# Attention stage of a two-layer hybrid backbone: the order of the four query sweeps, and the places of the side work

### Which function is being tuned?

```python
def _attend(q, k, v):                       # 8 query heads, 4 key/value heads, 64 wide
    ...
        s = jnp.einsum('bqhgd,bkhd->bhgqk', qi, k, preferred_element_type=jnp.float32) * scale
        p = jax.nn.softmax(s, axis=-1).astype(v.dtype)
        return jnp.einsum('bhgqk,bkhd->bqhgd', p, v)

def _layer(x, mod, pos, ctx, ...):          # ctx is None for prompts; latents also read cached keys
    h = _rmsnorm(x, norm1_g) * (1 + scale1) + shift1
    z = h @ w_in
    ...
    attn = _attend(qa, keys, vals)
    hm, st_f, st_b = _mlstm_bidir(qm, km, vm, gm, st_fw, st_bw)     # gates: li, log_sigmoid(lf)
    ...
    fo = _fourier(fu)                       # Re(FFT2) over positions and channels
    merged = g_a * (attn @ w_pa) + g_m * (hm @ w_pm) + g_f * (fo @ w_pf)
    x = x + gate1 * (merged @ w_out)
    x = x + gate2 * ((jax.nn.silu(fg) * fv) @ w_ffn_out)
```

### What was edited?

The two latent sweeps come first, as sweeps 0 and 1, and the two prompts become sweeps 2 and 3. The eight one-unit items so move from units 0 to 7 to units 80 to 87, and the latent items from 8 to 87 to 0 to 79. The transposes follow their sweeps: `tr` 2 and 3 at units 46 and 49, `tr` 4 and 5 at 80 and 82, `tr` 0 at 85, and `tr` 1 alone behind the last unit, where `tr` 4 and 5 stood. All gate pieces but one move eight units ahead (the one at 54 goes to 47, seven ahead), and so does ScalarE's part of them, from unit 23 to unit 15. Of the fills, `u` and `ab` 0 to 7 keep their units, `ab` 8 to 11 come one ahead, the first `ada` goes from 17 to 22, and the others are one to six units later or (in layer 1) at other units of the same stretch.

```diff
-SWEEPS = [(0, 0, 2, 0, 256), (256, 256, 2, 2, 256), (512, 512, 10, 4, 512), (1024, 512, 10, 4, 512)]
+SWEEPS = [(512, 512, 10, 4, 512), (1024, 512, 10, 4, 512), (0, 0, 2, 0, 256), (256, 256, 2, 2, 256)]
+
+TR_SWEEP = (2, 3, 0, 0, 1, 1)
+SWEEP_TR = (3, 5, 0, 1)
...
 FILL_A = [(n, "u", n) for n in range(6)] + [
-    (6, "ab", 0), (7, "ab", 1), (7, "tr", 0), (8, "ab", 2), (9, "ab", 3), (10, "ab", 4), (11, "ab", 5), (11, "tr", 1),
-    (13, "ab", 6), (14, "d256", 0), (15, "ab", 7), (16, "d256", 1), (17, "ada", 4), (18, "ab", 8), (19, "ab", 9), (20, "ab", 10),
-    (21, "ab", 11), (24, "d1k", 0), (27, "d1k", 1), (30, "d1k", 2), (33, "ny", 0), (37, "d1k", 3)]
-FILL_E = [(NU, "tr", 4), (NU, "tr", 5)]
-FILL = [FILL_A + [(41, "ada", 5), (47, "ada", 6), (51, "tr", 2), (53, "tr", 3), (57, "ada", 7), (62, "ada", 8), (67, "ada", 9),
-                  (77, "ada", 10)] + FILL_E,
-        FILL_A + [(47, "ada", 5), (51, "tr", 2), (53, "tr", 3), (57, "ada", 6), (67, "ada", 7), (77, "ada", 8)] + FILL_E]
+    (6, "ab", 0), (7, "ab", 1), (8, "ab", 2), (9, "ab", 3), (10, "ab", 4), (11, "ab", 5), (13, "ab", 6), (14, "d256", 0),
+    (15, "ab", 7), (16, "d256", 1), (17, "ab", 8), (18, "ab", 9), (19, "ab", 10), (20, "ab", 11), (22, "ada", 4),
+    (25, "d1k", 0), (29, "d1k", 1), (32, "d1k", 2), (35, "ny", 0), (39, "d1k", 3)]
+FILL_Z = [(80, "tr", 4), (82, "tr", 5), (85, "tr", 0)]
+FILL_E = [(NU, "tr", 1)]
+FILL = [FILL_A + [(43, "ada", 5), (46, "tr", 2), (49, "tr", 3), (53, "ada", 6), (59, "ada", 7), (64, "ada", 8), (69, "ada", 9),
+                  (79, "ada", 10)] + FILL_Z + FILL_E,
+        FILL_A + [(46, "tr", 2), (49, "tr", 3), (53, "ada", 5), (59, "ada", 6), (69, "ada", 7), (79, "ada", 8)] + FILL_Z + FILL_E]
...
-GATE_AT = {u: n for n, u in enumerate((9, 12, 14, 19, 29, 32, 34, 39, 42, 44, 49, 52, 54, 59, 62, 64, 69, 72))}
+GATE_AT = {u: n for n, u in enumerate((1, 4, 6, 11, 21, 24, 26, 31, 34, 36, 41, 44, 47, 51, 54, 56, 61, 64))}
...
-                sw = (0, 1, 2, 2, 3, 3)[n]
+                sw = TR_SWEEP[n]
...
-        fill("tr", 4)
-        fill("tr", 5)
+        fill("tr", 1)
...
-            if u == 23:
+            if u == 15:
...
-                dve.wait_ge(self.x_ps, FILLS[l]["tr", sw - 2][1])
+                dve.wait_ge(self.x_ps, FILLS[l]["tr", SWEEP_TR[sw - 2]][1])
...
-        taken("tr", 4)
-        taken("tr", 5)
+        taken("tr", 1)
```

### Where does the old version spend its time?

How to read it: one execution, slowest core, us unless ns; L and a number is a source line. 1 busy time by engine, 2 the same in 40 slices (tenths; PEclk the granted TensorE clock), 3 DMA queues, 4 the chain that set the end, 5 groups by cost and what they waited for, 6 DMA issues and landing times.

```text
span 1896.0 us, 29602 instructions; the slowest of 8 cores (1886.4 to 1896.0 us)
## 1 busy us (share of the span) xinstructions
PE 1697.7 (90%) x10808; PEld 844.1 (45%) x10808; DVE 791.7 (42%) x1183; ACT 691.5 (36%) x1038; POOL 363.8 (19%) x411
## 2 busy tenths in 40 slices
PE   5498778779999999999987878877999999999999
PEld 4153335644444444444434334554444444444454
DVE  1566564554444521221136756656444452221111
ACT  3535567332223611111144456943222361111111
POOL 2164111531111010100005710244111101000000
PEclk9698898879999999999998889988999999999999
DMA  9930549657536053344544034652763605334461
GB/s 217 205 68 17 80 64 130 82 79 160 72 37 86 1 67 45 45 46 42 58 59 154 9 62 68 96 80 33 170 77 34 89 1 67 45 45 46 60 96 56
DMA packets 226108, 139.61 MB, mean 74 GB/s; under 512 B 103472, under 2 KB 209840, under 8 KB 225968
## 3 DMA queue, kind: packets, MB, share of 16 engines
q0 software_dynamic: 190000, 95.33, 40.9%
q1 hardware_dynamic: 35968, 42.38, 7.3%
HBM read 211.52 MB, written 21.50 MB: 123 GB/s over the span
## 4 chain that ended last, share of the span: by engine, by line
PE 72%; DVE 8%; ACT 7%; issue 5%; DMA 3%; POOL 2%; another core or an unknown queue 1%; ACTq 1%; DVEq 0%; SPq 0%; POOLq 0%
PE bank L1248 24%; PE bank L1187 13%; PE bank L1264 12%; PE bank L1196 4%; PE bank L1217 4%; ACT PT_u L1432 3%; DMA adab_u<-w_ada 2%; PE bank L919 2%; PE bank L933 2%; PE bank L1147 1%; DVE cvb_u L1710 1%; PE bank L954 1%; PE bank L842 1%; PE bank L982 1%; PE bank L798 1%
## 5 line engine op out<-in xcount | busy, mean ns | idle before, releaser
L1248 PE MATMUL bank<-hT_u,wb_u 128*128 128x512 bf16 x2112 | 456.2, 379 | 0.0
L1248 PEld LDWEIGHTS bank<-hT_u,wb_u 128*128 128x128 bf16 x2112 | 206.5, 98 | 249.2 <-issue 0.8
L1187 PE MATMUL bank<-hT_u,wb_u 128*128 128x512 bf16 x1152 | 260.5, 383 | 4.1 <-DVEq L1570 4.1
L2037 DVE TENSOR_TENSOR hid_u<-bank,fsl_u 128x512 bf16<-128x512 f32 x132 | 90.9, 691 | 348.4 <-ACT fsl_u L1548 348.4
L1264 PE MATMUL bank<-hid_u,wb_u 128*128 128x512 bf16 x1056 | 235.4, 379 | 0.0
L1548 ACT ACTIVATE fsl_u<-bank 128x512 bf16<-128x512 f32 x132 | 78.6, 597 | 354.8 <-PE bank L1248 354.0
L1432 ACT ACTIVATE PT_u<-bank 128x1024 bf16<-128x1024 f32 x176 | 168.5, 1034 | 60.7 <-PE bank L919 59.9
L1528 ACT ACTIVATE sg_u<-bank 128x512 f32<-128x512 f32 x144 | 86.0, 598 | 259.0 <-PE bank L1187 259.0
L1187 PEld LDWEIGHTS bank<-hT_u,wb_u 128*128 128x128 bf16 x1152 | 113.6, 99 | 142.9 <-issue 9.9
L1264 PEld LDWEIGHTS bank<-hid_u,wb_u 128*128 128x128 bf16 x1056 | 103.4, 98 | 119.6
L609 POOL DMA_DIRECT2D wb_u<-w_f x44 | 38.5, 888 | 435.0 <-PE bank L1248 357.1
(11 more groups left out here) (202 smaller groups left out, 2136.9 us busy)
## 6 DMA issues: line engine op xcount, KB each, us to landing
wb_u<-w_f POOLq DMA_DIRECT2D x44, 512.0 KB, 7.6
wb_u<-w_ada POOLq DMA_DIRECT2D x20, 1024.0 KB, 12.0
xs<-xT_u SPq DMA_DIRECT2D x6, 2048.0 KB, 26.3
wb_u<-w_in POOLq DMA_DIRECT2D x48, 256.0 KB, 5.5
xT_u<-xs SPq DMA_DIRECT2D x6, 2048.0 KB, 18.6
wb_u<-w_f POOLq DMA_DIRECT2D x16, 704.0 KB, 7.9
xtmp_u<-xin SPq DMA_DIRECT2D x12, 512.0 KB, 8.9
wb_u<-w_in POOLq DMA_DIRECT2D x6, 1024.0 KB, 39.8
```

What stands on the lines that cost most here:

```text
L1187: mm = pe.matmul(banks[(6 * i + gi) % 8][:], lhsT=gv[:, k, gi * 128:(gi + 1) * 128], rhs=self.hT[:, k, tok], start=(k == 0), stop=(k == 7))
L1248: mm = pe.matmul(banks[(2 * i + gv) % 8][:], lhsT=wv[:, k, c0:c0 + 128], rhs=self.hT[:, k, tok], start=(k == 0), stop=(k == 7))
L2037: dve.tensor_tensor(out=self.hid[:, j, nt * 512:(nt + 1) * 512], in0=self.banks[(2 * i + 1) % 8][:], in1=self.fsl[i % 2][:], op=ALU.mult). ...
```

### What were the times without the change?

| | us |
|---|---|
| median of the timed runs | 1901.35 |
| fastest of them | 1896.97 |
| profiled execution, its own time | 1897.58 |
| its span, slowest core | 1896.0 |
| spans of the eight cores | 1886.4 to 1896.0 |
| PE busy in the span | 1697.7 (90%) |
| DVE busy | 791.7 (42%) |
| ACT busy | 691.5 (36%) |

### Faster or slower?

Change in run time: +0.55%.

The kernel after takes 1908.96 us (median; 1906.23 to 1910.23), against 1898.3 us for the kernel before (median of four runs; 1900.25 us with all six): a ratio of 1.0055, 95% interval 1.0045 to 1.0065. In some runs the chip is in a slower state, some per cent above the others (two of the six before, 2003.64 and 2033.24 us), and these runs are left out of every comparison here. The change costs 10.7 us by these medians, and about 10.4 us by the profiled spans (medians of the eight cores, 1892.0 and 1902.5 us).

The account below looks back on a forecast made before the run. TensorE was taken to pace the attention stage's first third, ScalarE its end (one exponential every 0.93 us). Per layer 3.6 us cost less 3.6 us saved gave nothing: from 1897 to 1901 us, 1899 us expected, range 1888 to 1909.

Parts of the forecast that it names:

- forecast of no change: Attention stage, both layers: same work in another order, 3.6 us cost less 3.6 us saved; within 2% chance 0.97.
- the chain would cost 3.6 us per layer at the end: Attention stage's end: little work hides the one-unit items' normalisation, so eight follow at 1.38 instead of 0.93 us.
- the same amount would be saved: Each layer: moved transposes, a shorter tail and fewer early waits for normalised rows save 3.6 us.
- one transpose fill less behind the last unit: Tail behind the last unit: one transpose fill instead of two, 0.9 us less of 3.0 us.
- the moved transposes and the early waits: Two transposes leave TensorE's stretch for chain gaps, 1.9 us; early waits for normalised rows shrink about 0.8 us, each layer.
- the stall behind the zeroing of the gate buffers: TensorE's 3.5 us wait for VectorE moves from a modulation fill to the fourth `ab`, about as long.
- The suspicion that the shifted gate pieces are the loss: Attention stage: rival theory in the experiments, loss from gate pieces and fills at other units, not the end chain; no chance given.

### Why the forecast of no change was wrong

The kernel became 0.55% slower (1908.96 against 1898.3 us; ratio 1.0055, interval 1.0045 to 1.0065), where the forecast saw costs and savings cancel, 3.6 against 3.6 us in each layer. The time lies inside the forecast's range, 1888 to 1909 us, by 0.04 us, and that is luck: the cost came, a fifth larger than forecast, and of the savings nothing was left at the stage's end.

The main cause is the chain of the eight one-unit prompt items at the end of the attention stage. Each of them fills the value banks, waits for VectorE's reciprocal and normalisation, and only then lets the next one begin, so they follow each other every 1.4 us, where latent units at that place follow every 0.93 us, paced by ScalarE. From the exponential of unit 80 to the last normalised row the stage takes 13.7 and 13.6 us in the two layers, against 9.1 us before: 9.1 us of the 10.4 us by which the spans grew. Letting the items use the two banks in turns, with nothing else touched, brings that stretch to 11.6 and 10.3 us and the kernel to 1.0014 of the time before; on cores that kept the full clock the stretch goes from 13.4 to 13.6 us down to 10.0 to 10.7 us. The same items at the start of the stage cost nothing that can be found: there TensorE's projections run beside the chain, and the first eight units take 18.4 us with prompt items and 18.3 us with latent ones (layer 0).

Point by point:

- That the chain would cost 3.6 us per layer at the end (eight items at 1.38 instead of 0.93 us) was right in kind and a fifth too low: the stretch grew by 4.5 us. At the full clock the steps are 1.36 to 1.54 us and the stretch grows by 4.3 to 4.5 us. On 12 of the 16 cores and layers the granted clock was lower for part of the chain, and steps at 1.2 GHz take 1.56 us and more. Of the three transpose copies that VectorE has beside the chain on core 0 in layer 0, only one lengthens its step (1.54 us), so the transposes put there were mostly hidden.
- That the same amount would be saved failed, and this is the step that turned the result. One part of it, 0.9 us per layer for one transpose fill less behind the last unit, never showed: from the last normalised row to the mLSTM core's first weights it is 8.6 us before and after in layer 0, 7.9 and 8.5 us in layer 1. The price was taken from a row at the lower clock, sixteen transposes in 1.87 us. At the full clock the same sixteen take 1.05 us, and eight 0.61 us. After the change the eight run at the lower clock on 12 of the 16 cores and layers, behind the waits of the chain, and take 1.01 us there, nearly as long as sixteen at the full clock. With the two banks in turns seven of the eight cores ran them in 0.61 us in layer 1. In layer 1 the 24 transposes that open the next stage moreover took 2.72 us on all cores after the change, while three of eight cores ran them in 1.50 us before it.
- The other part, 2.7 us per layer from the moved transposes and the early waits, was earned and lost again. At unit 32 the new kernel is ahead by 2.0 and 2.7 us; by unit 68 nothing is left.
- In layer 1 it is lost to a queue. A gate piece went from unit 59 to unit 51, and a modulation fill from unit 47 to unit 53, so the piece now comes first. GpSimd issues a later weight load only when that fill has freed its buffer, and the copy that the gate piece needs stands behind that load in GpSimd's queue. VectorE so waited 6.1 us for a copy of 1.5 us, the normalisation behind it came late, TensorE waited 3.2 us, and behind that wait the granted clock was 0.51 for 6 us, nearly all at 1.2 GHz. Putting the fill at unit 44 removed these waits, and unit 80 came 2.1 us sooner, 2.8 us ahead of the kernel before, which is what the forecast had counted on. The forecast looked at TensorE and VectorE and did not read GpSimd's order.
- In layer 0 it is lost, as far as the traces tell, to pauses of TensorE behind no wait that the profile shows (3.3 us at one modulation fill). Those over 1.2 us come to 3.8 us per core after the change and 0.9 us before it. With the new order of the sweeps but the gate pieces and fills, the transposes apart, at their old units they come to 0.2 us, and unit 80 is reached at 110.0 us instead of 111.3 us. The kernels with the new places of the fills have 2.0 to 3.8 us, those with the old places 0.2 to 1.3 us. So the pauses come with the new places; they also differ by core and run, and their share in the measured difference is open.
- That the stall behind the zeroing of the gate buffers would come once and not twice was right: 4.1 us at the fourth `ab` fill, where it had been 3.5 us at a modulation fill.
- The suspicion that the shifted gate pieces are the loss has a true core. With the gate pieces alone moved and the prompt items still first, the kernel took 1.0070 of the time before: 6.2 and 6.5 us are lost by unit 80, about half of it where gate pieces now stand right ahead of the ends of latent items (behind 5.11 us of scans TensorE waits 2.42 us). But the changed kernel comes out even there. With the order of the sweeps alone changed, it took 1.0088, all of it lost at the end; the first 80 units were 0.5 and 1.0 us ahead. Neither half is better than both together, though 1.0070 and 1.0055 are not clearly apart.

The rows behind the price of the last transposes, layer 0: sixteen before the change (core 0, full clock), eight after it (core 3, lower clock).

```profile
325.01 1.05 PE L999 MATMUL bank<-identb_u,atok_u 128*128 128x128 bf16 x16 [1.26 <-DVE atok_u L1771]
```

```profile
330.27 1.01 PE L1003 MATMUL bank<-identb_u,atok_u 128*128 128x128 bf16 x8 [0.96 <-DVE atok_u L1774]
```

### What carries over to other kernels?

A chain of short dependent steps is priced by what else its engines have to do at that place: the same eight items were free beside long projections and cost 4.5 us per layer at the end, where little work stood between the steps. A saving is priced at the clock that the engine will have there: eight transposes fewer saved nothing here, where the eight that were left ran at the lower clock behind the chain (1.01 us instead of 0.61 us). If such items must go last, give them a second buffer before looking for better places for the side work. When side work is moved, follow every engine's queue, also that of the one that only issues loads: a load that waits for its buffer holds up all that stands behind it.

### What did the runs show of the hardware?

TensorE's pauses without a wait in the profile go with packets of instruction code. The page of the kernel after has a queue of 91 such packets with 1.49 MB, 16 KB each:

```profile
q8 instruction: 91, 1.49, 0.3%
```

All 15 pauses over 1.2 us between 60 and 112 us of the stage in layer 0 of the kernel after, over all cores, end 1.2 to 1.5 us after such a packet has been moved. One is the modulation fill at 305.69 us on core 0, 3.27 us idle; its packet ran from 303.39 to 304.36 us. From 300 to 308 us the weight load took 92.6% of the 16 DMA engines' time there:

```profile
q0 software_dynamic: 940, 0.95, 92.6%
q8 instruction: 1, 0.02, 0.8%
```

The seven pauses at the end of layer 1 with the order of the sweeps alone changed end 1.3 to 1.6 us behind such a packet too, and the four ahead of the last value product of layer 0 with two banks in turns 1.5 to 1.7 us. But 28 of the 43 packets that landed in the stretch of the 15 pauses brought none. Ahead of 21 of these the DMA engines were at least as busy (85% or more over 4 us) as ahead of the 15, so a dense weight load is not enough to cause a pause.

The sum of the pauses over 1.2 us in layer 0's stage is 0.9 us (mean of the cores) in the kernel before, 3.8 us in the kernel after and 2.0 us with the one modulation fill of layer 1 moved, so it moves by about 2 us where nothing in that layer was edited. That code loads waiting behind weight loads make the pauses would fit these numbers; it was not tested by a run. The Trainium skill (Runtime: NRT & Kernel Launch, section "Instruction fetch mechanics") says that code is refilled in 16 KiB blocks by a DMA queue of the sequencer's own, which agrees with the packets, and that crossing a block is mostly hidden, which holds for those 28 packets and not for the 15.
